# Expert gates from plain fp32 one-hot products, built on VectorE and ScalarE and no longer on GpSimd

**Trace summary.** One profiled execution on the slowest core, in us unless ns is written; L12 is line 12 of the kernel. 1 busy time (PEld: TensorE's weight loads), 2 busy tenths in 40 slices (PEclk: granted clock), 3 DMA queues, 4 the chain that ended last, 5 costly groups with the idle time before them and its releaser, 6 DMA issues.

```text
span 2662.0 us, 27379 instructions
## 1 busy us (share of the span) xinstructions
PE 2332.3 (88%) x11009; PEld 2000.0 (75%) x11009; DVE 1608.6 (60%) x2372; ACT 885.7 (33%) x1052; POOL 1011.4 (38%) x723
## 2 busy tenths in 40 slices
PE   6989998987777777777799999999998977899998
PEld 5747887887766767666698988777777756688887
DVE  3564346999976665666357577888854283432234
ACT  3453333332333333333233333223334343422222
POOL 1000013356679999999714234555101001100000
PEclk9999999998887787877899999999998977899999
DMA  3102322265555545555668788999842201222222
GB/s 135 46 16 99 111 95 103 88 198 166 190 168 204 193 170 204 179 210 178 236 224 312 283 293 323 392 380 383 297 152 85 97 14 40 74 101 102 95 95 79
DMA packets 128415, 453.36 MB, mean 170 GB/s; under 512 B 9504, under 2 KB 58784, under 8 KB 99616
## 3 DMA queue, kind: packets, MB, share of 16 engines
q1 hardware_dynamic: 31536, 225.46, 24.2%
q0 software_dynamic: 36864, 134.23, 14.2%
q10 hardware_dynamic: 59888, 91.92, 9.5%
HBM read 406.22 MB, written 45.35 MB: 170 GB/s over the span
## 4 chain that ended last, share of the span: by engine, by line
PE 63%; DVE 19%; issue 10%; ACT 4%; POOL 2%; DMA 2%; ACTq 1%; DVEq 0%
PE bank L421 18%; PE bank L423 18%; PE bank L422 18%; DVE resid L1675 4%; PE bank L726 2%; PE bank L727 2%; POOL hot_i L2180 1%; ACT high L916 1%; DVE hidden L1803 1%; DVE top_i L1625 1%; PE bank L573 1%; ACT weight_high L1184 1%; DVE key_score L1627 1%; DVE top_i L1631 1%; DVE same L1716 1%
## 5 line engine op out<-in xcount | busy, mean ns | idle before, releaser
L1413 DVE TENSOR_TENSOR low<-raw,high 128x2048 fp32r<-128x2048 f32 x181 | 420.5, 2325 | 643.3 <-ACT high L916 642.2
L421 PE MATMUL bank<-xt_high,high 128*128 128x384 f32 (+1 forms) x1736 | 662.6, 382 | 30.8 <-POOL xt_low L2107 10.3
L423 PE MATMUL bank<-xt_high,low 128*128 128x384 f32 (+1 forms) x1736 | 649.0, 374 | 0.0
L422 PE MATMUL bank<-xt_low,high 128*128 128x384 f32 (+1 forms) x1736 | 648.9, 374 | 0.0
L916 ACT ACTIVATE high<-raw 128x2048 fp32r<-128x2048 f32 x211 | 401.4, 1911 | 260.0 <-DMA raw<-in_weights 149.2
L2180 POOL TENSOR_SCALAR hot_i<-tables,pair_t 128x128 fp32r<-128x128 f32 x384 | 440.4, 1160 | 3.2 <-ACT weight_hl L1125 0.5
L421 PEld LDWEIGHTS bank<-xt_high,high 128*128 128x128 f32 x1736 | 349.7, 201 | 71.0 <-issue 36.8
L422 PEld LDWEIGHTS bank<-xt_low,high 128*128 128x128 f32 x1736 | 349.4, 201 | 27.0 <-issue 0.2
L423 PEld LDWEIGHTS bank<-xt_high,low 128*128 128x128 f32 x1736 | 347.4, 200 | 28.6
L421 PE MATMUL bank<-high,weight_high 128*128 128x512 f32 x768 | 300.7, 392 | 16.5 <-DVE weight_low L1806 16.5
L422 PE MATMUL bank<-low,weight_high 128*128 128x512 f32 x768 | 299.3, 390 | 0.0
(11 more groups left out here) (259 smaller groups left out, 3363.1 us busy)
## 6 DMA issues: line engine op xcount, KB each, us to landing
raw<-in_weights SPq DMA_DIRECT2D x83, 1024.0 KB, 4.8
raw<-in_u_tiles SPq DMA_DIRECT2D x64, 1024.0 KB, 6.2
raw<-in_v_experts SPq DMA_DIRECT2D x64, 1024.0 KB, 7.6
expert_gates<-staged ACTq DMA_DIRECT2D x12, 2048.0 KB, 10.3
gate_in<-expert_gates ACTq DMA_DIRECT2D x32, 768.0 KB, 11.5
spilled_hidden<-hidden ACTq DMA_DIRECT2D x23, 768.0 KB, 7.8
hidden<-spilled_hidden ACTq DMA_DIRECT2D x23, 768.0 KB, 10.5
resid<-in_x SPq DMA_DIRECT2D x4, 512.0 KB, 6.3
```

The lines of the kernel that those rows point to most:

```text
L421: T.matmul(o, l[0], r[0], start=first, stop=False)
L422: T.matmul(o, l[0], r[1], start=False, stop=False)
L423: return T.matmul(o, l[1], r[0], start=False, stop=last)
L1413: V.tensor_tensor(low_items[n % RING][:, :], raw_items[n % RING][:, :], high_items[n % RING][:, :].bitcast(F32), ALU.subtract).then_inc(*u ...
```

**Timings so far.**

| what | value |
| --- | --- |
| time, median of 3 (lowest to highest) | 2664.15 us (2662.48 to 2668.96) |
| the profiled execution: its time, its span | 2663.7 us, 2662.0 us |
| mean granted TensorE clock | 0.924 of full speed |
| busy: TensorE, VectorE, ScalarE, GpSimd | 88%, 60%, 33%, 38% |
| choice stage (about 540 to 771 us), 600 to 700 us of it: TensorE, VectorE, GpSimd busy | 70.3, 91.0, 62.7 us of 100 |
| gate stage | 771 to 1308 us |
| value stage | 1348 to 1992 us |
| DMA queues: rows 134.23 MB, items 225.46 MB, gates and spills 91.92 MB | 14.2%, 24.2%, 10.5% of 16 engines' span |

**Computes.**

```python
q = (xc @ w_query).reshape(c, PEER_HEADS, 2, D_HALF)
sc = jnp.einsum('chpd,hpkd->chpk', q, sub_keys)
sv, si = lax.top_k(sc, PEER_TOPK)
cand = sv[:, :, 0, :, None] + sv[:, :, 1, None, :]
cidx = si[:, :, 0, :, None] * N_KEYS + si[:, :, 1, None, :]
fv, fi = lax.top_k(cand, PEER_TOPK)
idx = jnp.take_along_axis(cidx, fi, axis=-1)
g = jax.nn.softmax(fv, axis=-1)
a = jax.nn.gelu(jnp.einsum('chkd,cd->chk', u_tab[idx], xc), approximate=False)
return jnp.einsum('chk,chkd->cd', g * a, v_tab[idx])
```

**Patch.** The one-hots become plain float32 instead of the rounded format (fp32r). VectorE compares both keys of four tokens in one instruction; before, it compared the second key alone and then multiplied by the high and the low part of the gate, and GpSimd compared the first key, one token at a time. ScalarE now multiplies the second one-hot by the gate, one token per instruction. TensorE does one plain product for each token instead of two rounded ones. The split of the gate into two parts goes. There are four buffers of one-hots and three of weighted ones. Thirteen hidden banks instead of 11 are computed beside each of the four choices, so the gate stage keeps 46 instead of 54. The gate stage takes 84 rows instead of 76, and each group of the value stage up to 5 instead of 6.

```diff
-CAND_BANKS = 11
+CAND_BANKS = 13
-HOTS = 3
+HOTS, WEIGHTED = 4, 3
-ROWS_CHOSEN, ROWS_HOT, ROWS_GROUP = 8, 76, 6
+ROWS_CHOSEN, ROWS_HOT, ROWS_GROUP = 8, 84, 5
...
             for quad in range(QUADS):
-                hi, hj = hot_i[quad % HOTS], hot_j[quad % HOTS]
                 bank = claim("out", ("gates", quad), ("staged", quad))
-                pe.wait_ge(*at("hot_i", quad))
-                pe.wait_ge(*at("hot_j", quad))
+                pe.wait_ge(*at("hot_w", quad))
                 for k in range(4):
-                    o = bank[:, k * P:(k + 1) * P]
-                    T.matmul(o, hi[:, k, :], hj[:, 0, k, :], start=True, stop=False)
-                    done = T.matmul(o, hi[:, k, :], hj[:, 1, k, :], start=False, stop=True)
+                    done = T.matmul(bank[:, k * P:(k + 1) * P], hot[quad % HOTS][:, 0, k, :],
+                                    hot_w[quad % WEIGHTED][:, k, :], start=True, stop=True)
...
+            def weigh_hot(quad):
+                if quad < QUADS:
+                    act.wait_ge(*at("hot", quad))
+                    if quad >= WEIGHTED:
+                        act.wait_ge(*at("gates", quad - WEIGHTED))
+                    for k in range(4):
+                        tok = 4 * quad + k
+                        done = A.activation(hot_w[quad % WEIGHTED][:, k, :], hot[quad % HOTS][:, 1, k, :], ACT.Copy,
+                                            scale=pair_t[:, 2, tok:tok + 1])
+                    done.then_inc(*up("hot_w", "hot_w", quad))
+
+            weigh_hot(0)
+            weigh_hot(1)
...
             for quad in range(QUADS):
+                weigh_hot(quad + 2)
...
-                same_key = same_j[quad % 2]
-                V.tensor_tensor(same_key, table("iota").unsqueeze(1).to_broadcast([P, 4, KEYS]),
-                                pair_t[:, 1, tok].unsqueeze(2).to_broadcast([P, 4, KEYS]), ALU.is_equal).then_inc(
-                    *up("same_key"))
                 if quad >= HOTS:
                     dve.wait_ge(*at("gates", quad - HOTS))
-                dve.wait_ge(*now("same_key"))
-                V.tensor_tensor(hot_j[quad % HOTS], same_key.unsqueeze(1).to_broadcast([P, 2, 4, KEYS]),
-                                pair_t[:, 2:4, tok].unsqueeze(3).to_broadcast([P, 2, 4, KEYS]), ALU.mult).then_inc(
-                    *up("hot_j", "hot_j", quad))
+                V.tensor_tensor(hot[quad % HOTS], table("iota").unsqueeze(1).unsqueeze(1).to_broadcast([P, 2, 4, KEYS]),
+                                pair_t[:, 0:2, tok].unsqueeze(3).to_broadcast([P, 2, 4, KEYS]), ALU.is_equal).then_inc(
+                    *up("hot", "hot", quad))
...
-            one_hots(0)
-            one_hots(1)
+            for quad in range(3):
+                one_hots(quad)
...
-                one_hots(quad + 2)
+                one_hots(quad + 3)
                 take_rows(rows_by_quad(quad))
...
-            def one_hots(quad):
-                if quad >= QUADS:
-                    return
-                tok = 4 * quad
-                pool.wait_ge(*at("pair_t", CHOICE[-1]))
-                if quad >= HOTS:
-                    pool.wait_ge(*at("gates", quad - HOTS))
-                for k in range(4):
-                    done = G.tensor_scalar(hot_i[quad % HOTS][:, k, :], table("iota"),
-                                           pair_t[:, 0, tok + k:tok + k + 1], None, ALU.is_equal)
-                done.then_inc(*up("hot_i", "hot_i", quad))
```

More of the change, by code:

```diff
@@ L278, in build @@
         gate_sum = place("gate_sum", 55296 + 512 * len(names), [2, PHEADS])
-        pair_t = place("pair_t", 73728, [4, DTOK])
-        weight_hl = place("weight_hl", 66048, [DTOK], F32R)
+        pair_t = place("pair_t", 73728, [3, DTOK])
         row_f = place("row_f", 65536, [PAIRS])
@@ L288, in build @@
         staged = [place(f"staged_{n}", 18432 + n * 16384, [KEYS, GATE_T])[:, :, :] for n in range(2)]
-        hot_i = [place(f"hot_i_{n}", 51200 + n * 2048, [4, KEYS], F32R)[:, :, :] for n in range(HOTS)]
-        hot_j = [place(f"hot_j_{n}", 57344 + n * 4096, [2, 4, KEYS], F32R)[:, :, :, :] for n in range(HOTS)]
-        same_j = [place(f"same_j_{n}", 69632 + n * 2048, [4, KEYS])[:, :, :] for n in range(2)]
+        hot = [place(f"hot_{n}", 51200 + n * 4096, [2, 4, KEYS])[:, :, :, :] for n in range(HOTS)]
+        hot_w = [place(f"hot_w_{n}", 67584 + n * 2048, [4, KEYS])[:, :, :] for n in range(WEIGHTED)]
         gate_in = [place(f"gate_in_{n}", 18432 + n * 6144, [GATE_CHUNKS, J * GATE_T])[:, :, :] for n in range(2)]
@@ L1122, in turn_choices @@
                 bank = filled("pair", tile)
-                A.activation(pair_t[:, 0:3, own], bank[:, 0:3 * P].rearrange("p (k t) -> p k t", k=3), ACT.Copy).then_inc(
-                    *up("pair_t"))
-                A.activation(weight_hl[:, own], bank[:, 2 * P:3 * P], ACT.Copy).then_inc(*up("pair_t", "pair_t", tile))
+                A.activation(pair_t[:, :, own], bank[:, 0:3 * P].rearrange("p (k t) -> p k t", k=3), ACT.Copy).then_inc(
+                    *up("pair_t", "pair_t", tile))
             for n, tile in enumerate(CHOICE):
@@ L1747, in vector_program @@
             dve.wait_ge(*now("choices"))
[L1748 to L1752, removed]
             def one_hots(quad):
```

**Forecast.** The prediction took GpSimd to bound the gate stage, and summed 2664 - 182 (gate stage) + 8 (choice stage) - 13 (value stage) = 2477 us, range 2435 to 2530 us.

**Outcome.** Faster: a run takes 9.0% less time than it did.

The kernel after takes 2424.61 us (median of 4 runs, 2423.05 to 2426.96), the kernel before 2663.32 us (2659.98 to 2668.96). The ratio is 0.9102, with a 95% interval of 0.9084 to 0.9121: 239 us less.

The account below looks back on a forecast made before the run.

Parts of the forecast that it names:

- this limit: Gate stage: GpSimd, 97% busy with one-hots and row fetches, bounds its 537 us; the change removes 440 us of one-hots.
- The products: Gate stage: TensorE's time for a quad's products stays, 0.9 us, with four plain ones in place of eight rounded ones.
- the step that failed: Gate stage: estimated at 3.7 us a quad, 355 us in all, which saves about 182 us.
- That allowance for coupling: Gate stage: four resources near 3 us a quad, coupled in order, are never fully busy, so 3.7 us a quad.
- The four weighting instructions of a quad: Gate stage: ScalarE gains four instructions of about 0.27 us each and comes to 2.9 us a quad.
- The choice stage: Eight banks, about 34 us of TensorE, move into this VectorE-bound stage and cost plus 8 us.
- this contention: Choice stage: GpSimd's four more splits disturb VectorE, the reason given for the plus 8 us.
- The value stage: One row of 1.3 us less in a group takes VectorE off the path in about 12 groups, minus 13 us.
- The sum: Whole kernel: 2664 - 182 + 8 - 13 = 2477 us.

**Why the prediction was right in its cause and wrong in its size.**

**The main cause, shown.** The gate stage was bound by GpSimd's 384 compares of the first key. They were busy for 440.4 of its 537 us, GpSimd in all for 521.6, while TensorE had a granted clock of 0.81 (a mean over its two levels, 1.2 and 2.4 GHz). Leaving out three of four compares from the fourth quad on in the old kernel, with everything else kept, took the stage from 537 to 343 us and the kernel to 2470.17 us; giving only this compare back to GpSimd in the new kernel took the stage from 296 to 458 us and the kernel to 2584.36 us. The prediction named this limit, although the profile marked TensorE's waits before the products as "issue": right.

**Why the compares were so slow, shown; the prediction took their mean as given.** A compare needs 590 ns alone, so 384 of them need 227 us. They took 440 because a compare that starts while VectorE is running an instruction waits for it: 178 of the 384 did and took 1.81 us on average, and the other 206 took 590 to 626 ns, even the 36 during which VectorE started one. With VectorE's one-hots cut from 128 keys to 4 in the old kernel, the mean compare fell from 1160 to 857 ns and the stage from 537 to 430 us (2561.53 us in all); with one compare a quad beside a VectorE that was 95% busy the mean rose to 1973 ns. So the engine that the change relieved was one that its neighbour had been holding up: by the 590 ns, 227 of the 440 us were the compares' own time and the rest was waiting. The Trainium skill, SBUF — State Buffer, "Who interferes with whom", says that GpSimd shares a port pair with VectorE under an exclusive lock, and that a VectorE instruction with two SBUF inputs contends with a GpSimd one that reads SBUF. These traces agree: a compare that started 0.28 us into a subtraction of 2.29 us with two inputs took 3.01 us, not 0.59.

**The products, right.** The prediction gave TensorE the same time for plain and rounded products, about 0.9 us a quad. A quad's products, where nothing was waited for, added 0.89 us to TensorE's time in either format. So plain products saved TensorE no time. That they need no split gate is what let one instruction of VectorE and ScalarE's copies replace the old ones; what that is worth apart from the moved compare was not tried.

**The gate stage, the step that failed.** The prediction worked out that TensorE, VectorE, ScalarE and the DMA engines would each need about 2.9 to 3.0 us a quad, and then allowed 3.7 us, 355 us for the stage, on the ground that four resources coupled in order would not all be busy. That allowance for coupling is the term that was wrong. The stage took 296.1 us, 3.08 us a quad: 59 us less than allowed, which is the whole error and a little more. In its place: TensorE was busy for 284 of 296 us, ScalarE for 262, VectorE for 254, and the DMA share was 0.89. TensorE's own work, 277 us by the spacing of its matmuls, is 2.9 us a quad as predicted, and the coupling cost about 20 us over it, not 75. With 54 banks in the stage instead of 46, it cost nothing that can be seen: 309.5 us for 310 us of TensorE work, at a clock of 1.00. The other three needed less than had been reckoned: VectorE 2.65, ScalarE 2.73 and the DMA engines about 2.75 us a quad. That they left TensorE nearly undisturbed fits this slack and the four and three buffers, but neither was varied. (The table of the kernel before has the queue of gates and spills at 10.5% of the DMA engines; the profile's page has 9.5%. The 290 us of transfers come out of the stage's share of 0.54 without it.)

**The last 20 us, open.** In the gate stage of the kernel after, the chain of work that ended last no longer runs mainly through TensorE; between 850 and 1000 us its longest parts go back and forth between VectorE and ScalarE and through late rows:

```profile
940.34 1.15 DVE hot L1762
941.51 1.28 ACT hot_w L1148 x4
944.07 1.17 ACT hot_w L1148 x4
948.79 1.92 ACT high L911
950.74 2.29 DVE low L1421
953.03 2.27 DVE hot L1762 x2
955.30 1.14 DVE row_normed L1673
956.71 12.86 DMA row_normed<-in_u_experts,row_i
969.60 1.23 DVE row_normed L1673
```

A row took 12.86 us to land here, with the DMA engines 96% busy, and TensorE was busy for all of that time, so a late row does not stop it at once; the medians of the four row buffers were 4.7 to 5.8 us in the kernel before and are 6.0 to 8.4 us in this one. Which of the three, VectorE, ScalarE or the DMA engines, would give most if relieved was not tried. The four weighting instructions of a quad, priced at 0.27 us each from one instruction, came to 1.28 us together. The Trainium skill, ScalarE: Activation LUTs, "What ACT_TABLE_LOAD costs", gives an instruction a fixed part, a part for each column, about 93 ns more for a pointer operand and 93 ns of overlap back to back; by it, 128 columns with a pointer scale make an estimate of 386 ns, and the trace agrees with a median of 389 ns.

**The choice stage, mis-sized.** Eight banks moved there were to cost 8 us; they cost about 22 us. It goes with the banks alone: in the profiles of three kernels with 13 banks beside each choice the first one-hot starts at 793.0 to 796.2 us, in those of four kernels with 11 at 771.3 to 776.8 us. VectorE bounds this stage and ran the same 369 instructions, but was busy for 230.3 instead of 210.8 us: GpSimd makes the low parts of the items there, about 4.8 us each, and its busy time in the stage grew from 137.7 to 157.1 us. The prediction had foreseen this contention in the other direction, GpSimd holding up VectorE, but gave it too little. The trace shows it instruction by instruction, here a shift of 128x128 on VectorE that takes 0.23 us where GpSimd is not subtracting:

```profile
566.56 4.61 POOL L2096 TENSOR_TENSOR low<-raw,high 128x2048 fp32r<-128x2048 f32 x1 [5.18 <-ACT high L911]
...
567.77 3.48 DVE L1709 TENSOR_SCALAR pos_a<-pos 128x128 uint32<-128x128 uint32 x1
```

It ends 0.08 us after GpSimd's subtraction. Counted over the stage, VectorE's row products, these shifts and its 128x2048 compares and products took 37 us more than their shortest times before and 55 us more after, all but 0.2 us of it in instructions that started during a subtraction; the difference of 18 us is nearly all of VectorE's 19.5 us. With the banks put back it was 37 us again. How many of these instructions meet a subtraction depends on where they fall in time.

**The moved banks were no gain, shown.** The new constants alone, in the old kernel, gave 2676.25 us, ratio 1.0055 (1.0037 to 1.0073), as GpSimd bound the gate stage. In the new kernel, with the banks put back, the time was 2418.46 us, ratio 0.9086 (0.9064 to 0.9108), against 0.9102 (0.9084 to 0.9121) with them moved. Those intervals overlap, so a loss from moving them is not settled by the times; the stages of the profiles give 22 us lost and 13 us won. That they brought a part worth speaking of is ruled out.

**The value stage, a little under-sized.** One row less in a group was to take VectorE off the path in about 12 groups, 13 us. It gave 19.0 us, and TensorE is now busy for 624.68 of 624.70 us there. The rows alone did it: from its first matmul to its last the stage takes 643 to 645 us in the three profiles with up to 6 rows in a group and 624 us in the four with up to 5, whatever the one-hots and the banks are.

**The sum.** 2477 us, less 59 for the gate stage, plus 15 for the choice stage, less 6 for the value stage, is 2427 us; measured 2424.61 us.

**What to carry to other kernels.**

Look for the full engine even where the waits name none: an engine at 97% in a stage with a slow TensorE clock was the limit here, and its instructions may be long only because a neighbour holds them up, so compare their shortest with their mean. Work given to GpSimd beside a busy VectorE cost 1.5 to 3.3 times its own time here, and the other way round a VectorE instruction of 0.23 us took up to 4.67 us. When the limit goes, look for the next one in the largest sum of work; with buffers for three or four quads this stage came within 0 to 7% of it, so an allowance of 25% for coupling was far too large.

**What the runs showed of the hardware that had not been expected.**

- A GpSimd compare of 128x128 took 590 ns at the least; its mean was 857, 921, 1160 and 1973 ns with VectorE busy for 45, 48, 62 and 95% of the stage (192 of 430 us with VectorE's one-hots cut, 222 of 458 with the compare put back into the new kernel, 334 of 537 before, 325 of 343 with one compare a quad).
- Which of the two waits is set by who is first. Compares during which VectorE started an instruction took 590 to 626 ns, as those that met none; compares started while VectorE was running one took 1.81 us on average. In the choice stage a VectorE shift of 0.23 us that started in a GpSimd subtraction ended 0.08 us after it, having taken 3.48 us.
- Row fetches are held up in the same way. In the gate stage of the kernel after, GpSimd issued one in 0.94 us in the 17 cases where VectorE was idle or started later, and in 1.68 to 1.93 us in the 60 cases where VectorE's one-hot compare, an instruction with two inputs, was already running.
- Four plain float32 products of 128x128x128, each two records in the trace, add 0.89 us to TensorE's time, as much as eight rounded ones (fp32r) of the same size.
- TensorE's granted clock followed the limit: 0.81 where GpSimd starved it, 0.98 to 1.00 in the same stage once it was fed.
